# A planner for TensorE's order that dates weight units later for the sample group's products

## The chip, the cores and the metric

The kernel runs on the 8 cores of one Trainium2 chip, each core on its own share of the batch, with no traffic between cores. The time is that of the slowest core, in microseconds (us) on the device.

## The reference

One step of a two-layer decoder, for a prompt group and a sample group that share all weights. Layer 0 is half a SwiGLU feed-forward, a gated linear attention (GLA) with a recurrent state, and half a feed-forward. Then keys and values are projected once. Layer 1 is half a feed-forward, dilated window attention over the shared keys and values, and half a feed-forward. Cut to what matters:

```
for layer in range(2):
    x = x + 0.5 * swiglu_ffn(rmsnorm(x), w_in, w_out)      # 1024 -> 2 x 2688 -> 1024
    x = x + (gla_mixer if layer == 0 else dilated_window_attention)(rmsnorm(x))
    x = x + 0.5 * swiglu_ffn(rmsnorm(x), w_in, w_out)
    if layer == 0: k, v = shared_kv(x)
```

A core gets one prompt row of 2048 tokens and four sample rows of 8 tokens, with the samples' GLA state and 2048 cached keys and values.

## The kernel before, in words

**Tiles.** The 2048 prompt tokens are four tiles of 512 (t0 to t3). The 32 sample tokens are one more tile, ts. Activations lie transposed: model dimension on the partitions, tokens along the free dimension. So a product of a prompt tile is a matmul of 128x512, and most products of the sample tile are matmuls of 128x32 with a whole 128x128 weight block loaded for each.

**Weights.** They are read from HBM once per prompt tile, as units: a feed-forward input unit (`fi`, from `wfi`) has 2048 columns, an output unit (`fo`, from `wfo`) 2688. There are two rings of 12288 columns in SBUF, so about six units each. Ring 0 serves t0, then t2; ring 1 serves t1, then t3. The sample tile has no ring: it uses the units of t0, which therefore have two users. `weights(slot)` issues a unit's DMA from GpSimd's queue (line 530) as soon as all users of the place that it overwrites have been issued, and the DMA waits on the chip for those users. Both rings share that one queue, in one order.

**Threads and the planner.** Each tile is a Python generator (`tile_thread`) that yields operations with their reads, writes and an estimated cost; side chains (the SwiGLU's activation, the residual, the norm) are threads of their own. `Threads.run` simulates the five engines while the kernel is built: it asks `S.start_of` for the earliest start of each thread's next operation, takes those within 0.15 us (`TIE`) of the earliest, and picks the one with the lowest urgency value. `S.op` then enters it in its engine's list with the semaphores that it waits for. So each engine's order is fixed when the kernel is built, and an engine whose next instruction waits holds everything behind it on that engine.

**Ranks.** For TensorE the urgency is the thread's rank. The sample tile's thread has rank -20 (`TS.rank`), t1 and t3 have 10, t0 and t2 have 0, or 20 once they have used 24 feed-forward units more than the other ring. So a sample product goes first as soon as the planner takes it for ready. The side threads that the sample tile spawns share its base of -20 (`th[5]`).

**Estimated landing.** A DMA's end is planned as the shared DMA clock plus its bytes, plus a latency:

```
DMA_BW = 315e3
DMA_LAT = 3.2
self.dma_free = max(self.dma_free, t0 + cost) + nbytes / self.DMA_BW
tok = (ent[0].name, ent[1], "dma:" + dma, self.dma_free + self.DMA_LAT)
```

Here `cost` is 1.0 us for a weight unit, and nbytes is 512 for each of its columns. `lastw[key][3]` is that planned end.

**Who uses a unit.** The matmuls of feed-forwards and projections are issued through the helper `mm` (line 634), four sample units at once in `fg` (line 858), the samples' cached keys and values in `fs` and `fp` (lines 1624 and 1657). In the names of the profile, `hsb` and `rsb` are the sample tile's activations, `h` and `r` a prompt tile's, `ring` is the weights.

Of the kernel before, what the change touches and what calls it, by code (L numbers as in the profile page):

```python
# [13 lines left out]
PE, ACT, DVE, PL, SP = ENGS  # L14
# [142 lines left out]
class Threads:  # L157
# [15 lines left out]
    def urgency(self, th):  # L173
# [3 lines left out]
        if eng == PE and th[3][8] != FULL:  # L177
            if th[3][8] == self.S.shape:
                rank -= 50
            elif self.S.free[PE] - self.S.ready(th[3][3], th[3][4]) < self.HOLD and \  # L180
                    sum(t[3] is not None and t[3][8] == th[3][8] and self.S.ready(t[3][3], t[3][4]) <= self.S.free[PE] for t in self.live) < 2:
                rank += 100
        if eng in (ACT, DVE):
            return (self.S.ready(th[3][3], th[3][4]) + self.FAVOUR * rank, th[1])
        return (-1e9 + rank, th[1])

    FAVOUR = 0.02
    HOLD = 0

    def run(self):  # L190
        S = self.S
        while self.live:
            self.live.sort(key=lambda h: (h[0] + h[5](), h[1]))
            moved = False
            for th in list(self.live):
                while th[3] is None:
                    if th[4] is not None:
                        if not th[4]():
                            break
                        th[4] = None  # L200
                        moved = True
                    try:
                        item = next(th[2])
                    except StopIteration:
                        self.live.remove(th)
                        moved = True
                        break
                    moved = True
                    if item[0] == "op":
                        th[3] = item  # L210
                    else:
                        th[4] = item[1]
            cands = [(S.start_of(th[3][1], th[3][3], th[3][4]), th) for th in self.live if th[3] is not None]
            if not cands:
                if moved:
                    continue
                if self.live:
                    def where(g):
                        out = []
                        while g is not None:  # L220
                            if getattr(g, "gi_frame", None) is not None:
                                out.append("%s:%d" % (g.gi_code.co_name, g.gi_frame.f_lineno))
                            g = getattr(g, "gi_yieldfrom", None)
                        return " > ".join(out)
                    raise RuntimeError("deadlock of threads: %s" % [(h[0], where(h[2])) for h in self.live])
                break
            m = min(c[0] for c in cands) + self.TIE
            th = min((c for c in cands if c[0] <= m), key=lambda c: self.urgency(c[1]))[1]
            _, eng, fn, reads, writes, cost, dma, nbytes, shape = th[3]
            th[3] = None  # L230
            S.op(eng, fn, reads, writes, cost, dma, nbytes, shape)
# [1591 lines left out]
```

How the kernel before makes its waits and increments, by code:

```python
                def body(e):  # L142
                    for waits, fn, inc in self.ops[ename]:
                        for s, v in waits:
                            e.wait_ge(self.semobj[s], v)
                        if fn is not None:
                            ins = fn(e)
                            ins.then_inc(inc[0], inc[1])
```

## Time and profile before

| what | value |
|---|---|
| time, median of 3 runs | 2630.88 us (2454.18 to 2691.64) |
| profiled execution's own time | 2313.1 us |
| its span, slowest core (core 5) | 2311.6 us |
| spans of the 8 cores | 2299.6 to 2311.6 us |
| granted TensorE clock, mean | 0.996 to 0.998 |
| PE (TensorE) busy | 2277.2 us, 99% |
| DVE (VectorE) / ACT (ScalarE) busy | 52% / 50% |
| weight DMAs, GpSimd's queue | 84.9% of 16 DMA engines' span |

How to read it: the span runs from the first to the last instruction of a core. Busy time counts the instructions of an engine; matmuls overlap, and their ends are modelled. "Idle before" is the time in which an engine did nothing before an instruction, put down to what released it. The profiled execution is one execution, and is 318 us (12%) below the median of the three runs, which were not profiled.

### The profile page before, as it was taken

What the parts mean: (1) busy time and instruction counts of PE and PEld (TensorE: products, weight loads), DVE (VectorE), ACT (ScalarE), POOL (GpSimd) and SP (SyncE); (2) the same over time, 40 slices, a digit from 0 to 9 for tenths busy, and PEclk for the clock granted to TensorE, in tenths of its full rate; (3) what the DMA queues carried; (4) which work ended last, traced back from release to release, by engine and by line L of the source; (5) the groups of instructions that cost most, each with busy time, mean ns of one, the idle gap of its engine ahead of it and who ended that gap; (6) DMA issues with size and microseconds to landing.
All of it is one profiled execution on the core that took longest, in us unless ns stands there. A gap on an engine that the chain in (4) does not pass through costs nothing.

```text
span 2311.6 us, 40989 instructions; the slowest of 8 cores (2299.6 to 2311.6 us)
## 1 busy us (share of the span) xinstructions
PE 2277.2 (99%) x14044; PEld 1087.4 (47%) x14044; DVE 1211.3 (52%) x2119; ACT 1151.6 (50%) x2176; POOL 319.5 (14%) x599
## 2 busy tenths in 40 slices
PE   8999999999999999999999999999999999999999
PEld 4444544544444444445444445445444444444544
DVE  4535665566435566356532445645663355735742
ACT  4635745655542465444552256456455335644551
POOL 2111111111111111110111111111111111011010
PEclk9999999999999999999999999999999999999999
DMA  9997998878988999797999898888999989598793
GB/s 177 171 172 141 169 153 141 141 133 153 162 153 137 183 151 169 140 157 155 154 170 190 151 174 153 147 143 144 162 165 164 165 157 169 103 165 145 147 169 89
DMA packets 101466, 357.12 MB, mean 154 GB/s; under 512 B 12400, under 2 KB 17552, under 8 KB 101136
## 3 DMA queue, kind: packets, MB, share of 16 engines
q0 software_dynamic: 84144, 326.25, 84.9%
q1 hardware_dynamic: 16832, 27.21, 3.8%
q8 instruction: 117, 1.92, 0.3%
q10 hardware_dynamic: 288, 1.05, 0.2%
q14 instruction: 85, 0.70, 0.1%
HBM read 663.17 MB, written 15.40 MB: 294 GB/s over the span
## 4 chain that ended last, share of the span: by engine, by line
PE 94%; DMA 4%; issue 1%; DVE 1%; ACT 1%; POOL 0%; ACTq 0%; DVEq 0%; POOLq 0%
PE pst L634 89%; DMA ring<-wfi 2%; DMA ring<-wfo 1%; PE pst L858 1%; PE pst L1475 1%; DMA x<-xp 0%; PE pst L1497 0%; DVE h L650 0%; ACT pb L639 0%; PE pst L1537 0%; PE pst L1093 0%; PE pst L1110 0%; PE pst L1111 0%; PE pst L1501 0%; ACT h L639 0%
## 5 line engine op out<-in xcount | busy, mean ns | idle before, releaser
L634 PE MATMUL pst<-h,ring 128*128 128x512 bf16 x6144 | 1377.1, 380 | 3.7 <-DVE h L650 1.2
L634 PEld LDWEIGHTS pst<-h,ring 128*128 128x128 bf16 x6144 | 592.2, 98 | 712.6 <-issue 30.7
L634 PE MATMUL pst<-r,ring 128*128 128x512 bf16 x3136 | 705.3, 379 | 2.3 <-DVE r L647 2.3
L639 ACT ACTIVATE pb<-pb 128x512 f32<-128x512 f32 x856 | 536.5, 631 | 76.1 <-DVE pb L942 15.3
L639 ACT ACTIVATE pb<-pst 128x512 f32<-128x512 f32 (+1 forms) x472 | 278.8, 596 | 474.4 <-PE pst L634 470.9
L647 DVE TENSOR_TENSOR pb<-pb,pst 128x512 f32<-128x512 f32 x368 | 251.5, 686 | 475.5 <-ACT pb L639 473.0
L634 PEld LDWEIGHTS pst<-r,ring 128*128 128x128 bf16 x3136 | 301.8, 98 | 357.6 <-issue 4.9
L530 POOL DMA_DIRECT2D ring<-wfi x336 | 177.7, 530 | 1055.5 <-PE pst L634 895.4
L639 ACT ACTIVATE h<-x 128x512 bf16<-128x512 f32 x188 | 117.0, 628 | 356.3 <-DVE x L650 275.1
L647 DVE TENSOR_TENSOR r<-pb,pst 128x512 bf16<-128x512 f32 x336 | 230.0, 686 | 46.7 <-DVE pb L647 39.6
L650 DVE SCALAR_TENSOR_TENSOR x<-pst,x 128x512 f32<-128x512 f32 x128 | 88.1, 688 | 181.8 <-PE pst L634 181.8
L650 DVE SCALAR_TENSOR_TENSOR h<-x,CF,pb 128x512 bf16<-128x512 f32 x224 | 150.8, 744 | 15.2 <-ACT pb L639 12.8
L530 POOL DMA_DIRECT2D ring<-wfo x128 | 67.6, 528 | 545.0 <-PE pst L634 437.0
L647 DVE TENSOR_TENSOR pb<-pb,h 128x512 f32<-128x512 f32 x115 | 79.1, 689 | 46.4 <-ACT h L639 45.6
L634 PE MATMUL pst<-ring,h 128*128 128x512 bf16 (+1 forms) x384 | 73.0, 344 | 0.0
L643 ACT COPY r<-pst 128x512 f32<-128x512 f32 (+3 forms) x104 | 51.2, 492 | 28.3 <-PE pst L1565 12.5
L530 POOL DMA_DIRECT2D ring<-wgl x64 | 33.8, 530 | 206.9 <-PE pst L634 186.2
L647 DVE TENSOR_TENSOR x<-x,pst 128x512 f32<-128x512 f32 x64 | 43.8, 685 | 25.0 <-PE pst L634 24.9
L639 ACT ACTIVATE h<-pst 128x512 bf16<-128x512 f32 (+4 forms) x96 | 44.8, 509 | 17.8 <-PE pst L1475 11.8
L634 PEld LDWEIGHTS pst<-ring,h 128*128 128x128 bf16 x384 | 37.3, 98 | 33.2 <-issue 0.9
L639 ACT ACTIVATE spb<-pst 128x32 f32<-128x32 f32 (+3 forms) x66 | 14.1, 217 | 56.0 <-PE pst L634 32.0
L647 DVE TENSOR_TENSOR r<-r,pst 128x256 f32<-128x256 f32 (+1 forms) x64 | 28.8, 449 | 22.8 <-ACT r L643 16.3
(161 smaller groups left out, 1059.0 us busy)
## 6 DMA issues: line engine op xcount, KB each, us to landing
ring<-wfi POOLq DMA_DIRECT2D x336, 512.0 KB, 10.1
ring<-wfo POOLq DMA_DIRECT2D x128, 672.0 KB, 8.6
ring<-wgl POOLq DMA_DIRECT2D x64, 512.0 KB, 9.9
y_p<-x SPq DMA_DIRECT2D x32, 256.0 KB, 7.0
x<-xp SPq DMA_DIRECT2D x14, 512.0 KB, 8.8
ring<-wqd POOLq DMA_DIRECT2D x12, 512.0 KB, 12.9
ring<-wod POOLq DMA_DIRECT2D x16, 384.0 KB, 10.0
ring<-wkv POOLq DMA_DIRECT2D x8, 512.0 KB, 8.5
```

The lines of the kernel that those rows point to most:

```text
L530: yield O(PL, (lambda e, u=u, dst=dst: e.dma_start(out=dst, in_=u.src)), first.get(u.uid, []), writes=[u.key], cost=1.0, dma="w%d_%d" % (s ...
L634: ins = e.matmul(out, lhsT=l, rhs=r, start=(start and i == 0), stop=(stop and i == last), skip_group_check=skip)
L639: return O(ACT, lambda e: e.activation(out=out, in_=in_, func=func, scale=scale, bias=bias), reads, writes, c_act(n))
L643: return O(ACT, lambda e: e.copy(out=out, in_=in_), reads, writes, c_act(n))
L647: return O(DVE, lambda e: e.tensor_tensor(out=out, in0=a, in1=b, op=op), reads, writes, c_dve(n, rate))
L650: return O(DVE, lambda e: e.scalar_tensor_tensor(out=out, in0=a, scalar=s, in1=b, op0=op0, op1=op1), reads, writes, c_dve(n))
L858: ins = e.matmul(PS[b][32 * z:32 * z + 32, 0:256], lhsT=T.h[:, kt, :], rhs=vs[z][:, kt, :], start=(kt == 0), stop=(kt == 7))
L1475: ins = e.matmul(PS[bs[hp]][:, bi * 256 + jj * 128:bi * 256 + jj * 128 + 128], lhsT=KT[hp * 64:hp * 64 + 64, jj, sl_(k0, 128, kst)], rhs=T ...
```

## The change

`Threads` gets a method `begin`, which takes the place of `S.start_of` when the candidates for the next operation are listed. For an operation on TensorE of a thread whose base is -20, that is the sample tile and its side threads, the start is no earlier than 1.5 us after the planned landing of each weight unit that the operation reads. `S.op`, which books the operation, is as before, and so are the DMA estimates, the ranks, the rings and the instructions themselves.

```
     FAVOUR = 0.02
+    ROOM = 1.5
+
+    def begin(self, th):
+
+        t = self.S.start_of(th[3][1], th[3][3], th[3][4])
+        if th[3][1] == PE and th[5]() == -20:
+            for r in th[3][3]:
+                if isinstance(r, tuple) and r[0] == "wu":
+                    t = max(t, self.S.lastw[r][3] + self.ROOM)
+        return t
...
-            cands = [(S.start_of(th[3][1], th[3][3], th[3][4]), th) for th in self.live if th[3] is not None]
+            cands = [(self.begin(th), th) for th in self.live if th[3] is not None]
```

## Rows read from the trace of the kernel before

**Rows 1.** The page: its head, busy times, and shares of the chain

```profile
span 2311.6 us, 40989 instructions; the slowest of 8 cores (2299.6 to 2311.6 us)
...
PE 2277.2 (99%) x14044; PEld 1087.4 (47%) x14044; DVE 1211.3 (52%) x2119; ACT 1151.6 (50%) x2176; POOL 319.5 (14%) x599
...
PE 94%; DMA 4%; issue 1%; DVE 1%; ACT 1%; POOL 0%; ACTq 0%; DVEq 0%; POOLq 0%
```

**Rows 2.** TensorE's waits on core 5: in total, times, longest

```profile
PE pst L634 <- DMA ring<-wfo: 5.2, 3, 2.6
PE pst L634 <- DMA ring<-wfi: 4.7, 6, 1.8
PE pst L1497 <- ACT h L639: 3.4, 2, 2.6
...
PE pst L634 <- DVE r L647: 2.9, 2, 2.3
```

**Rows 3.** The sample tile's products by form: busy, mean ns, idle before them

```profile
L634 PE MATMUL pst<-rsb,ring 128*128 128x32 bf16 x784 | 25.3, 176 | 5.2 <-DMA ring<-wfo 5.2
L634 PE MATMUL pst<-hsb,ring 128*128 128x32 bf16 x576 | 20.2, 176 | 4.7 <-DMA ring<-wfi 4.2 <-DVE rsb L647 0.5
...
L858 PE MATMUL pst<-ring,hsb 128*32 128x256 bf16 x480 | 15.9, 274 | 0.4 <-DMA ring<-wfi 0.4
```

**Rows 4.** TensorE in order of time, 20 to 62 us: start, length, instructions

```profile
24.36 0.55 PE L634 MATMUL pst<-hsb,ring 128*128 128x32 bf16 x16 [0.21 <-DMA ring<-wfi]
...
31.35 0.55 PE L634 MATMUL pst<-hsb,ring 128*128 128x32 bf16 x16 [0.85 <-DMA ring<-wfi]
31.75 3.61 PE L634 MATMUL pst<-h,ring 128*128 128x512 bf16 x16
...
46.57 0.55 PE L634 MATMUL pst<-hsb,ring 128*128 128x32 bf16 x16 [1.36 <-DMA ring<-wfi]
...
56.19 0.55 PE L634 MATMUL pst<-hsb,ring 128*128 128x32 bf16 x16 [1.75 <-DMA ring<-wfi]
```

**Rows 5.** The same view near 500, 750 and 1074 us

```profile
499.92 0.68 PE L634 MATMUL pst<-rsb,ring 128*128 128x32 bf16 x21 [1.51 <-DMA ring<-wfo]
500.45 1.89 PE L634 MATMUL pst<-r,ring 128*128 128x512 bf16 x8
...
750.18 0.68 PE L634 MATMUL pst<-rsb,ring 128*128 128x32 bf16 x21 [2.56 <-DMA ring<-wfo]
...
1074.02 0.68 PE L634 MATMUL pst<-rsb,ring 128*128 128x32 bf16 x21 [1.16 <-DMA ring<-wfo]
```

**Rows 6.** Chain that ended last, 488 to 500 us: start, length, piece

```profile
488.23 2.61 issue
...
490.85 8.93 DMA ring<-wfo
```

**Rows 7.** TensorE's waits for weights on core 6

```profile
PE pst L634 <- DMA ring<-wfo: 5.6, 4, 2.7
...
PE pst L634 <- DMA ring<-wfi: 2.1, 3, 0.9
```

**Rows 8.** Spans of cores, mean granted clock

```profile
core 1: 2307.2 us, clock 0.996
...
core 5: 2311.6 us, clock 0.996
```

**Rows 9.** Core 5 by stretch: length, busy PE, PEld, DVE, ACT, POOL, clock, DMA

```profile
485.00:505.00 20.00, 18.49 (x147) 9.29 (x144) 12.50 (x29) 5.86 (x13) 2.31 (x5) 1.00 0.84 141
735.00:755.00 20.00, 17.44 (x134) 9.89 (x133) 13.86 (x23) 8.78 (x18) 3.17 (x6) 1.00 0.81 129
...
274.00:278.00 4.00, 1.67 (x29) 1.22 (x28) 4.00 (x8) 3.58 (x9) 0.53 (x1) 1.00 1.04 162
278.00:282.00 4.00, 4.00 (x12) 1.50 (x11) 2.57 (x8) 0.98 (x2) 0.53 (x1) 0.57 1.04 165
```

**Rows 10.** GpSimd's longest wait in total, on core 5

```profile
POOL ring L530 <- PE pst L634: 1633.7, 433, 13.2
```

## The prediction

> **What bounds the kernel now.** I read the page first. TensorE is busy 2277.2 of 2311.6 us, and the chain that ended last is 94% TensorE [rows 1]. So what any reordering can win by closing gaps is at most 2311.6 - 2277.2 = 34.4 us, 1.5%. The reader should see there that a change of order alone, on the clock of this execution, has no 2% to find.
>
> Then TensorE's own waits, to see how much of the 34.4 us the change addresses. Waits for a weight DMA on core 5 are 5.2 + 4.7 us [rows 2], and 0.4 us at the four-unit product [rows 3], 10.3 us in all. The view by form shows whose they are: 5.2 us stand before the sample tile's output products (x784), 4.2 us of the 4.7 before its input products (x576), 0.4 us before its four-unit products [rows 3]. That is 9.8 us in front of sample products. The missing 0.5 us stands before other products, which the rule does not touch.
>
> The order of time shows what kind of waits they are. Four lie in the first 60 us, where the rings fill: 0.21, 0.85, 1.36 and 1.75 us [rows 4]. Four come later: 1.51, 2.56, 1.16 [rows 5] and the 0.4 of the four-unit product. Right behind each one TensorE has prompt products to do, such as 8 matmuls in 1.89 us [rows 5] or 16 in 3.61 us [rows 4]. So the sample product was put ahead of work that was there.
>
> The chain explains the lateness. Before the wait of 1.51 us, a `wfo` unit needed 2.61 us from the release of its place to its issue and 8.93 us from issue to landing, 11.5 us in all [rows 6]. The planner's formula gives 1.0 + 2688 x 512 / 315000 + 3.2 = 8.6 us for it when the DMA clock is free. It was 2.9 us later than planned; the planner lets a product go 0.15 us before the planned landing.
>
> **The change, part by part.** Nothing is added or removed on any engine: the same instructions, another order.
>
> *Sample products wait longer in the plan.* A product that was picked right at the planned landing is now picked at least 1.5 - 0.15 = 1.35 us later, if another operation can start before. Take from each of the eight waits 1.35 us or what it has. Left are 0.01 and 0.40 of the early ones, 0.16 and 1.21 of the late ones, 1.8 us. That removes 9.8 - 1.8 = **8.0 us**. What fills the place is a whole product, and the shortest one shown takes 1.89 us [rows 5], so the 1.21 us may go as well. The bounds of this term are therefore 9.8 us removed, and 0 if the products that wait were not picked close to their planned landing, or if the filler needs the same late unit. In the first 60 us t0 runs one unit behind the sample tile: after the wait at 31.35 it does 16 matmuls, a whole older unit [rows 4]. So the filler is there, and I take 8.0.
>
> *The later sample products.* 1.35 us or one product later is nothing for TensorE, which has prompt work. The sample tile's chain is off the path: its last wait stands at 1074 us [rows 5], less than half of the span. I cost this at nothing; the cover is the prompt tile behind it, and without that cover it costs the 1.35 us each time.
>
> *The rings.* A ring-0 unit is free when both t0 and the sample tile have used it. Where t0 is last, nothing moves. Where the sample tile becomes last, the refill is issued up to one product later, and because GpSimd's queue is one order for both rings, the DMAs behind it too. GpSimd waits 433 times for a product, 1633.7 us in total [rows 10]: the queue is mostly waiting already, so each delay there passes on to a landing. It then costs TensorE only what the unit's slack does not cover. No row shows that slack. Below is 0; above is the largest wait for a weight in these rows, 2.7 us [rows 7], for each such unit. I take 0, because t0 trails.
>
> *All later work is planned anew.* The greedy plan after the first deferred pick is another plan. The waits outside the weights, such as 3.4 and 2.9 us [rows 2], are drawn again. Some have a second price. After the wait of 2.33 us near 277 us (part of the 2.9 [rows 2]), TensorE, busy for 1.67 of 4 us, was granted 0.57 in the next 4 us after 1.00, so the lower level of 1.2 GHz for most of it [rows 9]: about 1.7 us more. A mean clock of 0.996 on core 5 [rows 8] is some 9 us lost in this way in all. Such places can vanish or double; I take +2.5 us, between -12 (all of the 3.4 + 2.9 and about half of the 9 gone) and +15 (as much again, and a little over).
>
> The Trainium skill bears on the second price of the waits that go ("TensorE: Matmul & The Clock Gate", section on the HAM clock gate): an idle stretch lets the gate fall back to the lower clock, so a DMA wait costs more than its own length. Around the waits at 500 and 750 us the granted clock is 1.00 [rows 9], so here these waits cost their length alone. By the rule the gain would be a little larger, by the rows it is 8.0.
>
> **The sum.** -8.0 + 2.5 = -5.5 us: 2313.1 becomes about **2307.6 us**, -0.24%. The slowest core must agree: core 6 has 5.6 + 2.1 = 7.7 us of such waits [rows 7] and core 1 is at 2307.2 before it loses any [rows 8], so no other core holds the end up. The profiled execution is 318 us below the median shown. On the median's scale the ratio 0.9976 gives 2624.6, and I forecast **2625 us**.
>
> **Rivals.**
>
> 1. *Nothing happens.* Most units land long before use, few picks are touched, and the ones that waited wait again because their filler needs the same unit. For: only 8 of many hundred sample products waited. Against: prompt work stood ready behind those. Time 2313 profiled, 2631 by the median.
>
> 2. *Other waits take their place.* The new plan draws worse: up to +15 us, so to 2328 profiled, 2648 by the median. For: the order before has only 34.4 us of idle TensorE in all [rows 1], so more plans lie above it than below. Against: the rule removes the class of wait that the plan cannot foresee.
>
> 3. *The sample tile holds the ring (slower by over 2%).* If deferral makes it the last user of many ring-0 units, each refill starts about 1.5 us late, GpSimd's single queue passes this to ring 1, and TensorE stands for it. Place: line 530 in the first 1100 us. It decides from 46 / 1.5, about 31 such units without slack; the sample tile uses 141 weight units (4 x 29 of feed-forwards, 25 others). Then 2359 us and more, 2684 on the median's scale. Against: the DMA engines, full at 1.04 near 276 us, have room at 0.81 to 0.84 in two other stretches [rows 9], and t0 trails.
>
> 4. *The clock decides.* The same program took 2313.1 us profiled and 2454 to 2692 in the three runs. Nothing in the trace shows where that came from: the granted clock is 0.996 [rows 8]. A longer matmul time for a part of the run would do it, and it would swamp 5 us: the median of the changed kernel may lie anywhere from 2307 to 2700 with no cause in the change.
> The Trainium skill has a rule that could be behind it (same page, the warning on the peak-current limiter in the same section): with three or more cores of a die in dense matmuls, the die is held at 13/16 of the clock. The trace of this execution disagrees, with eight cores in dense matmuls at 0.996. Held throughout, an estimate from that figure is 2277 x 16/13 + 36 = 2839 us, and neither kernel was seen there.
>
> **How the numbers follow.** A small gain of 2 to 11 us: 0.40. Nothing: 0.18. Other waits, under 2%: 0.17. The ring, over 2%: 0.05. The clock putting the two medians over 2% apart: 0.20, of which 0.12 faster (the before-median lies nearer the top of its runs) and 0.08 slower. About 2% is what a measurement of this kernel can tell from no change. So faster 0.12, within 2% 0.75, slower 0.13. The range takes in both levels at which the program before was seen. Low: the profiled one less the weight waits and some of the rest, 2300. High: the slowest run, 2692, plus some of rival 2, 2710. The likeliest case alone, on the profiled clock, is 2302 to 2311 us.
>
> **What would show it.** In the changed kernel's waits: weight waits in front of `hsb` and `rsb` products down from 9.8 to 2 us or less on core 5, and prompt products in front of them in order of time. If they are gone and the span is not shorter, rival 2: then the sum of the other TensorE waits, or the clock's loss, has grown by as much. Rival 3 would show as weight waits in front of `h` and `r` products in the first 1100 us. The prediction is wrong if PE idle stays near 34 us with the sample waits still there, or if spans at equal clock differ by over 15 us.

## The result and the profile after

The changed kernel took 2302.1 us in the median of 7 runs (2300.3 to 2303.7). The ratio to the kernel before is 0.9945, with a 95% interval of 0.9934 to 0.9957: 0.55% less, and 12.3 us between the medians that it compares. Four of the seven runs of before took 2454 us and more, a level at which other executions on record (2403 to 2654 us) show the cores of one die granted 0.85 to 0.96 of TensorE's clock and those of the other die 0.99 and over, so the ratio leaves them out and compares with the other three, 2311.5 to 2314.8 us. That is the level of the profiled execution, 2313.1 us, not that of the median on which I put the forecast of 2625 us. So against 2307.6 us, forecast on the profiled clock, the profiled execution of after is 2301.4 us: -11.7 us where -5.5 was forecast.

The page of after, against [rows 1]: the head, the busy times, the shares of the chain.

```profile
span 2299.9 us, 40959 instructions; the slowest of 8 cores (2289.3 to 2299.9 us)
...
PE 2276.7 (99%) x14044; PEld 1087.6 (47%) x14044; DVE 1209.1 (53%) x2119; ACT 1143.2 (50%) x2176; POOL 319.5 (14%) x599
...
PE 93%; DMA 5%; issue 1%; ACT 0%; DVE 0%; POOL 0%; SPq 0%; POOLq 0%; DVEq 0%; ACTq 0%
```

The same 14044 matmuls are busy for the same time on these two cores: the slowest was core 5, and is core 6 now. TensorE's idle time is 2299.9 - 2276.7 = 23.2 us in place of 34.4: of the 11.7 us in the span, 11.2 are idle time. Which idle time went is in the waits of the slowest core, against [rows 2] (what waits, for what: us in total, times, longest).

```profile
PE pst L644 <- ACT h L649: 3.4, 3, 2.6
PE pst L644 <- DMA ring<-wgl: 2.4, 3, 1.1
PE pst L644 <- DMA ring<-wfi: 1.8, 3, 0.9
PE pst L644 <- DMA ring<-wfo: 1.7, 3, 0.8
PE pst L737 <- DVE CB L1722: 1.5, 1, 1.5
PE pst L644 <- DVE r L657: 1.5, 2, 0.9
PE pst L1507 <- ACT h L649: 1.4, 2, 0.8
```

(Lines are 10 higher than before the change.) By form, against [rows 3]; the last column is the idle time before the group and what ended it:

```profile
L644 PE MATMUL pst<-h,ring 128*128 128x512 bf16 x6144 | 1373.8, 379 | 5.7 <-DMA ring<-wgl 2.4 <-DMA ring<-wfi 0.9 <-DVE r L657 0.5
L644 PE MATMUL pst<-r,ring 128*128 128x512 bf16 x3136 | 705.1, 379 | 1.6 <-DVE r L657 0.9 <-DMA ring<-wfo 0.6
L644 PE MATMUL pst<-rsb,ring 128*128 128x32 bf16 x784 | 25.3, 176 | 1.2 <-DMA ring<-wfo 1.0
L644 PE MATMUL pst<-hsb,ring 128*128 128x32 bf16 x576 | 20.5, 176 | 0.9 <-DMA ring<-wfi 0.9
```

Two things are to be seen. Sample products wait 1.0 + 0.9 = 1.9 us for weights, 9.8 before. And prompt products, which waited for weights for 0.5 us before, now wait 2.4 + 0.9 + 0.6 = 3.9 us. So weight waits fell from 10.3 to 5.9 us; the larger part of the 11.2 us is elsewhere.

These are two different cores. On core 5 itself the sample products still wait, after the change:

```profile
L644 PE MATMUL pst<-rsb,ring 128*128 128x32 bf16 x784 | 25.4, 176 | 2.4 <-DMA ring<-wfo 2.4
L644 PE MATMUL pst<-hsb,ring 128*128 128x32 bf16 x576 | 20.5, 176 | 1.9 <-DMA ring<-wfi 1.9
...
L644 PE MATMUL pst<-ring,hsb 128*32 128x256 bf16 x8 | 1.0, 272 | 0.7 <-DMA ring<-wkv 0.7
```

That is 5.0 us of the 9.8. In the mean of the 8 cores they wait 2.0 us, 5.2 before.

One place shows most of the rest: the stretch where the samples' attention stands between t0's. First the kernel before (stretch, length, busy PE with its count, PEld, DVE, ACT, POOL, granted clock, DMA share, GB/s):

```profile
826.00:870.00 44.00, 38.79 (x587) 20.91 (x583) 24.55 (x53) 27.71 (x77) 6.87 (x13) 0.87 0.96 154
```

and the same stretch after, on core 6:

```profile
826.00:870.00 44.00, 43.33 (x602) 22.77 (x601) 26.19 (x55) 29.39 (x78) 6.86 (x13) 0.96 0.97 157
```

TensorE is idle for 0.7 us of 44 in place of 5.2, and its granted clock is 0.96 in place of 0.87, a part of the time being at the lower level of 1.2 GHz. It is so on every core: busy for 37.6 to 40.5 us of this stretch before, 41.6 to 43.3 after. On core 5 no sample product waited for a weight in it before; its waits are not what the rule addresses.

### The profile page after: what moved, and what is told of

Same layout as the page of the kernel before. It is cut to its first block, busy times and chain, and to the rows that moved or that the text cites. A ratio compares the mean times of both kernels' runs of the same rounds, so it can differ in the third digit from the quotient of the medians.

```text
span 2299.9 us, 40959 instructions; the slowest of 8 cores (2289.3 to 2299.9 us)
## 1 busy us (share of the span) xinstructions
PE 2276.7 (99%) x14044; PEld 1087.6 (47%) x14044; DVE 1209.1 (53%) x2119; ACT 1143.2 (50%) x2176; POOL 319.5 (14%) x599
## 4 chain that ended last, share of the span: by engine, by line
PE 93%; DMA 5%; issue 1%; ACT 0%; DVE 0%; POOL 0%; SPq 0%; POOLq 0%; DVEq 0%; ACTq 0%
PE pst L644 89%; DMA ring<-wfo 2%; DMA ring<-wfi 1%; DMA ring<-wgl 1%; PE pst L868 1%; PE pst L1485 1%; DMA x<-xp 0%; PE pst L1507 0%; PE pst L1547 0%; PE pst L1103 0%; PE pst L1120 0%; PE pst L1121 0%; PE pst L1511 0%; PE pst L1570 0%; ACT h L649 0%
## 5 line engine op out<-in xcount | busy, mean ns | idle before, releaser
L657 DVE TENSOR_TENSOR r<-pb,pst 128x512 bf16<-128x512 f32 x336 | 229.9, 686 | 46.3 <-DVE pb L657 38.4
L649 ACT ACTIVATE spb<-pst 128x32 f32<-128x32 f32 (+3 forms) x66 | 13.9, 216 | 60.6 <-PE pst L644 42.9
L660 DVE SCALAR_TENSOR_TENSOR U<-U,dec,pst 128x256 f32<-128x256 f32 x64 | 30.5, 477 | 20.0 <-PE pst L1103 17.3
## 6 DMA issues: line engine op xcount, KB each, us to landing
ring<-wfi POOLq DMA_DIRECT2D x336, 512.0 KB, 11.5
```

What stands on the lines that cost most here:

```text
L649: return O(ACT, lambda e: e.activation(out=out, in_=in_, func=func, scale=scale, bias=bias), reads, writes, c_act(n))
L657: return O(DVE, lambda e: e.tensor_tensor(out=out, in0=a, in1=b, op=op), reads, writes, c_dve(n, rate))
L660: return O(DVE, lambda e: e.scalar_tensor_tensor(out=out, in0=a, scalar=s, in1=b, op0=op0, op1=op1), reads, writes, c_dve(n))
```

## The experiments

To read them, the table has the mean over the 8 cores of what the waits of each core's TensorE add up to. *Sample* are waits for weights in front of `hsb` and `rsb` products; those in front of prompt products, 0.5 to 2.1 us, are in no column. *Issue* are stalls that no semaphore explains. On two cores of each trace some 250 of the 14044 matmul records are missing, and the gaps that these leave are counted here: about 1.3 us of the 4.0 before and 1.2 of the 1.4 after. *Other* are waits for VectorE and ScalarE. *Clock* is half of the time at the lower level ahead of the last matmul, the most that it can cost. The time is that of one execution, but the median for after and, for before, the median of the three runs that the ratio uses.

| run | time | mean span | sample | issue | other | clock |
|---|---|---|---|---|---|---|
| before | 2314.4 | 2304.7 | 5.2 | 4.0 | 13.9 | 7.0 |
| after | 2302.1 | 2295.2 | 2.0 | 1.4 | 10.7 | 2.1 |
| TIE 0.2, no rule (e1) | 2311.9 | 2305.4 | 4.5 | 4.1 | 12.1 | 8.3 |
| TURN 0.1, no rule (e2) | 2308.3 | 2300.8 | 3.7 | 3.1 | 12.1 | 5.3 |
| FAVOUR 0.021, no rule (e3) | 2314.0 | 2305.8 | 5.2 | 5.1 | 13.8 | 7.3 |
| rule for cache units alone (e4) | 2313.3 | 2303.8 | 4.2 | 2.6 | 14.3 | 7.7 |
| rule, TIE 0.2 (e5) | 2310.8 | 2303.0 | 0.6 | 1.5 | 16.5 | 7.7 |
| rule, TURN 0.1 (e6) | 2301.0 | 2295.1 | 1.5 | 1.2 | 10.9 | 2.6 |
| rule, FAVOUR 0.021 (e7) | 2298.7 | 2294.9 | 0.9 | 1.3 | 11.1 | 2.8 |
| rule for all but cache units (e8) | 2302.5 | 2296.8 | 1.4 | 3.6 | 9.4 | 6.4 |
| before replayed, samples later (e9) | 2318.1 | 2311.9 | 1.0 | 5.8 | 18.7 | 7.5 |
| after replayed, samples earlier (e10) | 2318.1 | 2308.2 | 4.8 | 2.1 | 16.8 | 4.3 |
| TIE 0.1, no rule (e11) | 2315.1 | 2306.5 | 2.8 | 7.4 | 13.1 | 10.7 |
| rule, TIE 0.1 (e12) | 2303.2 | 2298.3 | 1.1 | 4.4 | 10.8 | 9.4 |
| prompt order before, rule off (e13) | 2325.9 | 2315.7 | 5.2 | 3.5 | 20.9 | 10.5 |
| prompt order before, rule on (e14) | 2309.7 | 2303.5 | 1.7 | 4.8 | 14.3 | 6.0 |
| prompt order after, rule off (e15) | 2327.8 | 2316.2 | 8.5 | 2.3 | 17.7 | 7.9 |
| prompt order after, rule on (e16) | 2303.6 | 2297.9 | 1.4 | 1.6 | 11.4 | 4.3 |
| ROOM 0.75 (e17) | 2310.4 | 2301.9 | 2.2 | 2.8 | 12.3 | 7.9 |
| ROOM 3.0 (e18) | 2311.8 | 2307.4 | 0.3 | 3.0 | 17.7 | 10.0 |

**Theory A**: the rule removes the samples' weight waits, and what went beyond them is the luck of the new plan. **Theory B**: the rule itself lowers the other waits and the lost clock.

### Other plans without the rule

A small change of a planner constant gives another order with the same instructions (e1, e2, e3); e4 has the rule for 12 units only.

```
-    TIE = 0.15          +    TIE = 0.2          (e1)
-TURN = 0.095            +TURN = 0.1             (e2)
-    FAVOUR = 0.02       +    FAVOUR = 0.021     (e3)
-                if isinstance(r, tuple) and r[0] == "wu":
+                if isinstance(r, tuple) and r[0] == "wu" and r[1][1] in ("ck", "cv"):      (e4, on the changed kernel)
```

> The kernel before with TIE 0.2 in place of 0.15 and no rule for weight units: the same instructions in another order, drawn without regard to landings. Theory A (the rule itself removes the waits of sample products for weights; the rest of the 11.7 us, other waits and lost clock, is the luck of a new plan): sample products still wait about 5 us a core for weights (5.2 before, 2.0 after, mean of 8 cores), while other waits and lost clock move by up to 5 us either way; 2305 to 2325 us. Theory B (the plan before was no worse than others, and the rule removes the other waits too): other waits 14 us and clock loss 7 us a core stay as they are within 2 us, and the time stays at 2313 within 3 us.

> The kernel before with TURN 0.1 in place of 0.095, a second redraw without the rule. Theory A: sample waits for weights about 5 us a core, the other waits and lost clock drawn anew, 2305 to 2325 us, and not the same as in the other redraws. Theory B: 2313 us within 3, other waits 14 and clock loss 7 us a core.

> The kernel before with FAVOUR 0.021 in place of 0.02 (the weight of the rank on ScalarE and VectorE), a third redraw without the rule. Theory A: sample waits for weights about 5 us a core, the rest drawn anew, 2305 to 2325 us. Theory B: 2313 us within 3.

> The rule for the units of the samples' cached keys and values alone (12 of some 150 units). Theory A: a fourth redraw from 800 us on; sample waits for weights as before (about 5 us a core), 2305 to 2325 us. Theory B (the rule acts where the samples' attention stands between the prompt's, near 850 us): the waits and the lost clock there go, some 5 to 8 us, and the time is 2305 to 2308 us, with the waits before 800 us as before.

Measured: 2308.3 to 2314.0 us, mean spans 2300.8 to 2305.8. Sample waits stay at 3.7 to 5.2 us a core, as both theories had it. Other waits and clock moved less than A allowed, and none came near after's. This spoke for B. But e3 is no draw of its own: TensorE's order agrees with that of before in 2406 of 2412 places. e2 and e4 are near relatives (2266 and 2250 places); e1 differs more (1910). Nor do the times tell these plans from before: the unchanged kernel took 2309.9 us beside them, and 2315.4 and 2317.6 us beside e13 to e16 and e17, e18. e4 did not clear the stretch near 850 us (38.4 us busy of 44), so the narrow form of B fell.

### The rule in other plans

```
 e5: the changed kernel,  TIE = 0.2
 e6: the changed kernel,  TURN = 0.1
 e7: the changed kernel,  FAVOUR = 0.021
 e8: + ... and r[0] == "wu" and r[1][1] not in ("ck", "cv"):
```

> The changed kernel with TIE 0.2: the rule, in another plan. The three redraws without the rule so far gave mean spans of 2300.8 to 2305.8 us a core (2304.7 before, 2295.2 after the change), other waits 12.1 to 13.8 and lost clock 5.3 to 8.3 us a core (10.7 and 2.1 after the change). Theory A (what went beyond the samples' weight waits was the luck of one plan): weight waits of the samples 2 us a core, other waits near 13 and lost clock near 7 us, mean span about 2301, time 2303 to 2312. Theory B (the rule lowers the others too, in any plan): other waits near 11, lost clock near 2 us, mean span about 2295, time 2299 to 2304.

> The changed kernel with TURN 0.1. Theory A: mean span about 2299 (2300.8 without the rule, less some 2 us of weight waits), lost clock 5 us or more a core, time 2303 to 2310. Theory B: mean span about 2295, lost clock near 2 us, time 2299 to 2304.

> The changed kernel with FAVOUR 0.021. Theory A: mean span about 2302 (2305.8 without the rule, less some 3 us of weight waits), time 2304 to 2312. Theory B: mean span about 2295, lost clock near 2 us, time 2299 to 2304.

> The rule for all units but the samples' cached keys and values. Theory A: again another plan, weight waits of the samples 2 us a core, the rest anywhere in the spread, 2300 to 2312. Theory B in its narrow form (it is the samples' attention, kept off its own landing, that unties the crowded place near 850 us): the lost clock there returns, 3 to 7 us, 2304 to 2308. Theory B in its wide form (all sample products): 2299 to 2304.

e6 and e7 came out like after, as B had it, but they are after: TensorE's order agrees with it in 2405 and in all 2412 places. (e7's 2298.7 us is the lowest time here, from one run, with after's order on TensorE; it was not repeated.) The one plan that is really another, e5, has the sample waits down to 0.6 us and still 2310.8 us. These are the waits on its slowest core:

```profile
PE pst L644 <- ACT h L649: 3.9, 4, 1.5
PE pst L644 <- DVE h L660: 3.0, 1, 3.0
PE pst L644 <- DVE rsb L654: 2.4, 1, 2.4
PE pst L644 <- DMA ring<-wfi: 1.6, 3, 0.7
```

Single waits of 3.0 and 2.4 us for VectorE stand where before has 1.2 and 0.5 us on its slowest core and after has none. That is theory A's draw, on the bad side. e8 lies between (2302.5 us with the lost clock back at 6.4 us); its order is that of after in 2197 places.

### Replaying a plan with only the samples moved

The plan is built twice. The first pass records the order of all picks; the second takes them in that order, and moves sample products alone: later until they pass the rule (e9, from the plan before), or earlier to their planned landing (e10, from the changed kernel's).

```
+            if mode == "defer" and late is None and self.sample(th) and self.begin(th) > self.start(th) + self.TIE:
+                late = (i, th)
+                continue
+            if late is not None and th[3][1] == PE and self.begin(late[1]) <= self.start(th) + self.TIE:
+                i, th = late
...
+            if mode == "hoist" and th[3][1] == PE:      # ready sample products go ahead of th
```

> The plan before is recorded and replayed pick by pick; only sample products planned under 1.5 us after their unit's landing are moved back until they are past it. The prompt products keep the order of before (2121 of 2123 places), the picks under 1.5 us fall from 206 to 18 of 270. So the rule acts without a new plan. Theory A (the rule's own effect is the samples' weight waits, the rest is the other plan): sample weight waits 5.2 to about 2 us a core, other waits near 14, lost clock near 7 us as before; mean span about 2301.5 (2304.7 before, 2295.2 after), time 2304 to 2309. Theory B (moving the sample products is what lowers the other waits and the lost clock): other waits near 11, lost clock near 2 us, mean span 2295 to 2297, time 2299 to 2304.

> The mirror image: the changed kernel's plan is replayed, and each sample product is moved forward to where it could start by its planned landing. The prompt products keep the changed kernel's order (2106 of 2123 places), the sample picks are as early as before (214 of 270 under 1.5 us; 206 before, 10 after). Theory A: sample weight waits back at about 5 us a core (2.0 after), other waits near 11 and lost clock near 2 us as after; mean span about 2298, time 2302 to 2307. Theory B: other waits 14, lost clock 7 us, mean span about 2304, time 2309 to 2314.

Both missed both theories: 2318.1 us. Sample waits moved as they should, to 1.0 and 4.8 us. The rest rose by more: the other waits by 4.8 and 6.1 us, with everything else of the sample tile kept in its old place. The waits on e9's slowest core (lines 65 higher than before):

```profile
PE pst L890 <- DVE spb L712: 3.0, 6, 0.9
PE pst L1625 <- issue: 2.9, 1, 2.9
PE pst L699 <- DVE r L712: 2.9, 2, 2.3
PE pst L699 <- ACT h L704: 2.8, 3, 1.9
PE pst L699 <- DMA ring<-wfo: 2.0, 2, 1.7
```

The first row is the samples' transposes, which did not wait at all before: their product now comes later, they do not, and TensorE stands. It is 3.0 us on every core of e9, and 2.7 on every core of e10; what else makes up the rise was not followed. So a product can't be moved without what follows from it. This part settled nothing between A and B.

### Two more plans

```
 e11: the kernel before,   TIE = 0.1
 e12: the changed kernel,  TIE = 0.1
```

> The kernel before with TIE 0.1, no rule: a new plan that differs in most places (unlike FAVOUR 0.021, whose order of TensorE was that of before in 2406 of 2412 places, so no independent draw). Theory A: sample weight waits 4 to 5 us a core, the rest anywhere, 2303 to 2320. Theory B: 2308 to 2314, as in the other plans without the rule.

> The changed kernel with TIE 0.1, the pair to the run before it. Theory A: sample weight waits 1.5 to 2 us a core, so some 3 us a core less than its pair from that, and the rest on either side: time 2298 to 2318. Theory B: at least 8 us below its pair, other waits and lost clock both lower.

12 us apart, as B had it, with sample waits 2.8 and 1.1 us. But the clock loss stayed at 9.4 us (10.7), where B wanted it lower.

### Crossing the prompt order with the rule

All prompt operations are taken in a recorded order, and the sample tile's operations, with all that follows from them, are placed freely between.

```
+        cands = [(self.begin(th), th) for th in have.values() if th[5]() == -20]
+        cands.append((self.begin(have[L[i]]), have[L[i]]))     # the next recorded operation of the others
+        m = min(c[0] for c in cands) + self.TIE
+        th = min((c for c in cands if c[0] <= m), key=lambda c: self.urgency(c[1]))[1]
```

> All operations of the prompt tiles, the weights and the prologue are taken in the recorded order of the plan before; operations of the sample tile are placed freely between them by the planner's own urgency, without the rule. A control: TensorE's order is that of before in 2309 of 2412 places. Both theories: sample weight waits near 5 us a core, other waits near 14, lost clock near 7, mean span 2303 to 2307, time 2309 to 2314.

> The same recorded prompt order of before, the sample operations placed freely with the rule (33 of 270 picks under 1.5 us, 208 in the run without the rule). Theory A (the rule is worth the samples' weight waits; the rest is the prompt order): sample weight waits 1 to 2 us a core, other waits near 14, lost clock near 7; mean span 2300 to 2302. Theory B (the rule lowers the rest too): other waits near 11, lost clock 2 to 3, mean span 2295 to 2297.

> The recorded prompt order of the changed kernel, the sample operations placed freely without the rule (211 of 270 picks under 1.5 us). Theory A: sample weight waits near 5 us a core, other waits near 11, lost clock 2 to 3; mean span 2297 to 2299. Theory B: other waits near 14, lost clock near 7, mean span 2303 to 2306.

> The recorded prompt order of the changed kernel, the sample operations placed freely with the rule: the second control, TensorE's order as in the changed kernel in 2398 of 2412 places. Both theories: sample weight waits 2 us a core, other waits near 11, lost clock near 2, mean span 2294 to 2297, time 2299 to 2304.

One control holds: e16 is at 2303.6 us. The other does not: e13 should be before and is 11 us above it, so the runs without the rule (e13, e15) carry a cost of the forced order itself, and the pairs off against on say too much for the rule. What can be read is the pair with the rule on, where only the prompt order differs: mean spans 2303.5 and 2297.9 us, 5.6 us apart, with the sample waits nearly the same (1.7 and 1.4). With the order of before, the stretch near 850 us is as it was before, although the rule is on; here on e14's slowest core:

```profile
826.00:870.00 44.00, 37.97 (x573) 20.77 (x572) 25.45 (x54) 28.02 (x75) 6.35 (x12) 0.88 1.02 166
```

Idle for 6.0 us and a clock of 0.88, as before (5.2 and 0.87). Its waits name the same instructions (lines 54 higher than before):

```profile
PE pst L1614 <- issue: 4.5, 1, 4.5
...
PE pst L688 <- DVE r L701: 2.9, 2, 2.3
```

The second is the row of before, to the tenth [rows 2]. With the prompt order of after, on e16's slowest core, the stretch is nearer to after's:

```profile
826.00:870.00 44.00, 41.83 (x570) 21.44 (x568) 23.92 (x51) 29.06 (x75) 6.34 (x12) 0.92 0.87 141
```

So, with the rule on, other waits (14.3 and 11.4 us) and stalls (4.8 and 1.6) go with the prompt order, as theory A has it. What the rule does under one fixed order is not shown, since e13 and e15 carry the other cost; and the order of after was itself made with the rule on.

### A smaller and a larger ROOM

```
-    ROOM = 1.5
+    ROOM = 0.75         (e17; e18: 3.0)
```

> The changed kernel with ROOM 0.75 (115 of 270 sample picks under 1.5 us; 206 before, 10 after). Theory A: sample weight waits between, 2.5 to 4 us a core; the rest as the plan draws it (TensorE's order is that of before in 2065 of 2412 places, so other waits 12 to 14 and lost clock 5 to 8 us are likelier than those of after); 2303 to 2312 us. Theory B (the rest goes with ROOM): other waits about 12.3, lost clock about 4.5, mean span about 2300, halfway.

> The changed kernel with ROOM 3.0 (no sample pick under 1.5 us). Theory A: sample weight waits 0 to 1 us a core, about 1.5 us less than after; the rest another draw, other waits 9 to 17 and lost clock 2 to 9 us, prompt products waiting for weights up to 2 us more since places in the ring come free later; 2298 to 2315 us. Theory B: other waits and lost clock at or below those of after (10.7 and 2.1), 2298 to 2302 us.

Sample waits go with ROOM as A says: 5.2 without, 2.2, 2.0, 0.3 us. (0.75 does nearly all of it, less left than the 2.5 to 4 expected.) The time does not: ROOM 3.0 has the fewest sample waits of all and 2311.8 us (2317.6 for the kernel before, beside it). The waits on its slowest core:

```profile
PE pst L644 <- DVE h L660: 9.7, 5, 3.2
PE pst L644 <- issue: 4.7, 28, 0.3
PE pst L1570 <- issue: 2.2, 2, 1.5
PE pst L644 <- ACT h L649: 2.0, 2, 1.6
```

Before products of a norm's output (`h`, line 660) it waits for 9.7 us, where the kernel before waits for 1.2 on its slowest core; that is where its gain went. (The 28 short waits for "issue" stand on a core with missing records.)

**What holds.** In six plans that differ with the rule (after, e5, e8, e12, e17, e18) the times are 2302 to 2312, mean 2306.8 us. In five without it (before, e1, e2, e4 with its 12 units, e11) they are 2308 to 2315, mean 2312.6 us. The rule's share that is shown is the samples' weight waits, 4.1 us a core on average without it and 1.3 with it, 2.8 us. The other waits, stalls and lost clock together are 25.1 against 22.9 us, well inside their spread (20.5 to 31.2, and 14.2 to 30.7).

That the rule gives more than this is neither shown nor excluded. With the same constants its plan is the faster one in all three pairs, by 12.3 us (before, after), 1.1 (e1, e5, run apart) and 11.9 (e11, e12), and e17 and e18 are 7.2 and 5.8 us below the kernel before that ran beside them. But one plan with the rule can lie 9.8 us above another that ran beside it (e5, e6), and eleven plans, some of them near relatives, are too few. This change met one of the best of its six (2302.1, beside 2302.5 and 2303.2 us).

## Why the prediction was wrong

- *What bounds.* Right in the main: on the slowest cores TensorE stayed busy for 2277 us, and 11.2 of the 11.7 us are idle time. In the mean of the cores the span fell by 9.5 us, 7.5 of them idle and 2.1 busy time (the lost clock went from 7.0 to 2.1 us), so gaps were not all that there was to win.
- *The samples' weight waits, -8.0 us with 1.8 left.* The mechanism was right, the size too large. From one slowest core to the other it is 9.8 to 1.9 us, which agrees by the luck of which core is slowest now; on core 5, for which I gave the sign of 2 us or less, it is 9.8 to 5.0 (-4.8), and in the mean 5.2 to 2.0 (-3.2). The first 60 us show the mechanism in place. Core 5, where the early waits were [rows 4], waited for weights there before sample products at two places instead of four (order of time, after):

```profile
45.21 0.55 PE L644 MATMUL pst<-hsb,ring 128*128 128x32 bf16 x16 [0.71 <-DMA ring<-wfi]
45.61 5.34 PE L644 MATMUL pst<-h,ring 128*128 128x512 bf16 x24
...
54.32 0.55 PE L644 MATMUL pst<-hsb,ring 128*128 128x32 bf16 x16 [1.24 <-DMA ring<-wfi]
```

  0.71 + 1.24 = 1.95 us are left of 4.17; I had 0.41. Why these two units were later than ROOM covers was not tried.
- *The rings, 0.* Too low: prompt products wait 3.9 us for weights on the slowest core in place of 0.5 (1.7 to 3.9 us on core 6 itself, 0.5 to 1.9 on core 5, 0.8 to 1.7 in the mean of the cores). A median `wfi` unit now takes 11.5 us from issue to landing on core 6, 10.1 before on core 5. Whether the sample tile became the last user of these units, against my reason that t0 trails it, was not looked at.
- *All later work planned anew, +2.5 us.* This is the step that failed, and it is the mis-sized term of the sum: the sign was wrong. On the slowest cores the other waits went from 15.3 to 9.8 us, the stalls from 1.8 to 0 and the busy time from 2277.2 to 2276.7: -7.8 us where I took +2.5. On core 5 itself it is -4.7 - 1.6 - 3.5 = -9.8, in the mean of the cores -3.2 - 2.6 - 2.1 = -7.9. The lost clock (8.5 to at most 5.1 us on the slowest cores) is no further part, since busy time holds it already: 8 wide matmuls took 3.10 us in place of 1.90 in a stretch at 0.57 near 840 us of before. With the weight waits, -7.9 + 3.4 - 7.8 = -12.3; 0.6 us beside the -11.7 of the span stay unplaced. No row gave the +2.5, and its lower bound adds up to -10.8 and not -12. I took the wrong side because I held the plan before for better than most. The five plans without the rule show that it is an ordinary one (2308 to 2315 us). Why the new plan is the better one stays open: luck of the draw, or in part the rule.
- *Two errors that offset each other.* The samples' waits gave 3 to 5 us where I took 8.0, the rest about 8 to 10 where I took a loss of 2.5. So that 2307.6 is only 5.5 us high is luck in part.
- *The level.* I put the forecast on the median shown, 12% above the profiled execution. All seven runs of after lay at the profiled execution's level; 2307.6 would have been the number to stand by, and it too is 5.5 us high.
- *The rivals.* "Nothing happens" was wrong in its ground too: 206 of 270 sample picks were planned within 1.5 us of the landing, 10 after. Rival 2 has the opposite sign: the new plan drew better. The ring's rival has its sign, weight waits before `h` and `r` products (+3.4 us), far from 46. The clock's rival: every trace read here shows a mean granted clock of 0.993 to 1.000, with eight cores in dense matmuls, so the peak-current rule of the Trainium skill ("TensorE: Matmul & The Clock Gate", section on the HAM clock gate) is borne out by none of them.
- *The second price of a wait.* The rule of the Trainium skill on the same page and section, that the clock falls back after an idle stretch, agrees with the place that I read, 1.67 us busy of 4 and then 0.57 [rows 9]. It does not cover all: after the change, on core 6, the clock falls behind 4 us in which TensorE was busy throughout, by the profile, with 119 matmuls, nearly all of them small (columns as above):

```profile
859.00:863.00 4.00, 4.00 (x119) 2.79 (x118) 2.76 (x8) 2.98 (x12) 1.58 (x3) 1.00 0.39 48
863.00:867.00 4.00, 4.00 (x12) 1.47 (x11) 1.43 (x5) 2.07 (x5) 1.58 (x3) 0.57 1.05 175
```

  So the lost clock is not a price of waits alone. I expected neither this nor that it would be paid back.

## What to carry to other kernels

When a greedy planner writes the order of all engines, any edit to it has two effects: the one meant, and a new draw of all the rest. Run a few edits of no meaning first and see how far they spread, beside what the unchanged kernel spreads by itself (here the five plans without the rule 2308 to 2315 us, the unchanged kernel 2310 to 2318), check that the order on the bounding engine really differs, and hold an edit's gain against that spread before you credit the edit. Compare a core with itself too: the slowest core can change, and did here. A product that is moved must take its followers with it: moving the samples' products alone cost more than their waits.

## What the runs showed that I had not expected

TensorE stalls within a run of identical small matmuls, with nothing in the profile that it waits for. This is the kernel before, in order of time:

```profile
858.45 0.99 PE L1657 MATMUL pst<-rsb,ring 128*64 128x8 bf16 x52
859.29 0.19 PE L1661 MATMUL pst<-rsb,CB 128*64 128x48 bf16 x2
859.41 0.24 PE L1665 MATMUL pst<-rsb,Vsn 32*64 32x24 bf16 x4
859.50 0.19 PE L1666 MATMUL pst<-rsb,CB 32*64 32x48 bf16 x2
859.62 1.18 PE L1537 MATMUL pst<-r,KT 64*32 64x32 bf16 x32
860.73 0.26 PE L1560 MATMUL pst<-h,Vg 32*64 32x32 bf16 x5
862.75 0.45 PE L1560 MATMUL pst<-h,Vg 32*64 32x32 bf16 x11 [1.76 <-issue]
```

It stands behind 97 matmuls issued in 2.5 us, in the middle of a group of 16, and lasts 1.7 to 3.7 us at the same line on all eight cores, 4.5 us in e14. After the change it is gone on seven cores (1.3 us is left on one, at the next line), with those groups spread between wide products. e12, also with the rule, has it on all eight (1.7 to 4.0 us), so it goes with the plan. What the engine lacks in it no run here shows.
